# Window attention by head pair over the four token tiles, its values split once per pair

## The edit

The units come in another order: pair by pair, and for each pair the four token tiles. The values of a pair's four tiles go to the four quarters of one PSUM bank (two banks alternate by pair), and ScalarE and VectorE take the high and low parts of 512 tokens at once, after the fourth tile. TensorE waits for `values_read` only at a pair's first tile, for the pair two before it.

```diff
-    UNITS2 = [(i, p) for i in range(NT) for p in range(Q_HEADS2 // 2)]
+    UNITS2 = [(i, p) for p in range(Q_HEADS2 // 2) for i in range(NT)]
...
                     pe.wait_ge(s["probs_t_copied"], u + 1)
-                    if u >= 2:
-                        pe.wait_ge(s["values_read"], u - 1)
+                    if i == 0 and p >= 2:
+                        pe.wait_ge(s["values_read"], p - 1)
                     for h in range(2):
                         for j in range(n):
-                            mm(ps[HD * h:HD * h + HD, 6 + u % 2, 0:P], vt2[:, max(i - 1, 0) + j, kv:kv + HD],
+                            mm(ps[HD * h:HD * h + HD, 6 + p % 2, i * P:i * P + P], vt2[:, max(i - 1, 0) + j, kv:kv + HD],
                                pt2[:, u % 2, h, j * P:j * P + P], j == 0, j == n - 1,
                                "values" if (h == 1 and j == n - 1) else None)
...
                     u = x - 4
-                    if u >= 0:
-                        i, p = UNITS2[u]
+                    if u >= 0 and u % NT == NT - 1:
+                        p = u // NT
                         act.wait_ge(s["values"], u + 1)
-                        act.activation(oh2[:, p, i * P:i * P + P], ps[:, 6 + u % 2, 0:P], ACT.Copy)\
-                           .then_inc(s["hi_ready"], 1)
+                        act.activation(oh2[:, p, :], ps[:, 6 + p % 2, :], ACT.Copy).then_inc(s["hi_ready"], 1)
...
-                def low_part(u):
-                    i, p = UNITS2[u]
-                    dve.wait_ge(s["hi_ready"], KD + u + 1)
-                    dve.tensor_tensor(ol2[:, p, i * P:i * P + P], ps[:, 6 + u % 2, 0:P],
-                                      oh2[:, p, i * P:i * P + P].bitcast(F32), ALU.subtract).then_inc(s["values_read"], 1)
+                def low_part(p):
+                    dve.wait_ge(s["hi_ready"], KD + p + 1)
+                    dve.tensor_tensor(ol2[:, p, :], ps[:, 6 + p % 2, :], oh2[:, p, :].bitcast(F32), ALU.subtract)\
+                       .then_inc(s["values_read"], 1)
...
-                    if u >= 5:
-                        low_part(u - 5)
+                    if u >= 5 and (u - 5) % NT == NT - 1:
+                        low_part((u - 5) // NT)
                 barrier()
```

## The computation

```python
SEQ, HEAD_DIM, N_Q_HEADS, N_KV_HEADS, WINDOW, BLOCK = 512, 64, 16, 2, 128, 128
...
    qb = q.reshape(B, NB, BLOCK, N_KV_HEADS, GROUP, HEAD_DIM)
    ...
    kb, vb = band(k), band(v)          # each block sees itself and the block before it
    scores = jnp.einsum('bnqhgd,bnjhd->bnhgqj', qb, kb).astype(jnp.float32) * (HEAD_DIM ** -0.5)
    ...
    valid = (kpos <= qpos) & (kpos > qpos - WINDOW) & (kpos >= 0)
    scores = jnp.where(valid[None, :, None, None], scores, NEG_INF)
    ...
    probs = jax.nn.softmax(jnp.concatenate([scores, sink], axis=-1), axis=-1)[..., :-1]
    out = jnp.einsum('bnhgqj,bnjhd->bnqhgd', probs.astype(vb.dtype), vb)
    return out.reshape(B, S, ATTN_WIDTH)
...
    merged = jax.nn.sigmoid(g_rnn) * (y_rnn @ w_br_rnn) + jax.nn.sigmoid(g_attn) * (y_attn @ w_br_attn)
```

## Where the time went without the edit

| what | value |
|---|---|
| median of three runs | 2918.8 us |
| profiled execution | 2918.67 us, span 2916.9 us |
| granted TensorE clock, mean | 0.957 of full speed |
| TensorE matmul, busy | 2654.1 us (91%) |
| VectorE, busy | 1211.5 us (42%) |
| ScalarE, busy | 1116.3 us (38%) |
| first layer's window attention, 880 to 900 us | in 20 us: TensorE 19.05, VectorE 18.65, ScalarE 19.22 us busy |

### Profiler output for the unedited kernel

The page is one execution under the profiler, slowest core; times in us unless marked ns, Lnnn a source line. Parts: engine busy times, 40 slices in busy tenths (PEclk is TensorE's granted clock), DMA queues, the critical chain, the costliest instruction groups (busy, mean ns, idle before and its releaser), DMA issues.

```text
span 2916.9 us, 30849 instructions
## 1 busy us (share of the span) xinstructions
PE 2654.1 (91%) x12190; PEld 2135.9 (73%) x12190; DVE 1211.5 (42%) x1851; ACT 1116.3 (38%) x1792; POOL 823.9 (28%) x350
## 2 busy tenths in 40 slices
PE   6888999999889989889899999989987998999996
PEld 5577787777756867677787887757776777787875
DVE  1776447777467046424331010484265243410113
ACT  2234325666437245234332132464263233422221
POOL 3120010000220444332244444302433331344442
PEclk9899989999989999999999999999998999999998
DMA  5142238899410323223223333201222331223231
GB/s 180 45 123 73 69 124 289 316 352 334 142 58 1 108 73 89 77 88 100 64 89 112 92 94 94 73 23 51 82 84 80 101 108 52 73 94 116 87 101 58
DMA packets 220031, 318.57 MB, mean 109 GB/s; under 512 B 17136, under 2 KB 175984, under 8 KB 219760
## 3 DMA queue, kind: packets, MB, share of 16 engines
q1 hardware_dynamic: 201136, 284.00, 30.7%
q10 hardware_dynamic: 16592, 24.72, 2.6%
q0 software_dynamic: 2160, 7.89, 0.7%
HBM read 300.81 MB, written 15.75 MB: 109 GB/s over the span
## 4 chain that ended last, share of the span: by engine, by line
PE 70%; DVE 12%; PEld 7%; ACT 4%; issue 4%; DMA 1%; ACTq 1%; PEldq 1%; DVEq 1%; POOL 0%
PE ps L594 65%; PEld ps L594 6%; PE ps L606 2%; PE ps L726 2%; DVE rows L1800 1%; ACT w_hi L1250 1%; DVE stats L1806 1%; DVE t L2238 1%; DMA rows<-in_x 1%; DVE stats L1807 1%; DVE pair_l L2045 1%; ACTq L1237 1%; DVE vbuf L2227 1%; DVE yl L2233 1%; DVE xc L1906 0%
## 5 line engine op out<-in xcount | busy, mean ns | idle before, releaser
L568 POOL TENSOR_TENSOR w_lo<-w_raw,w_hi 128x1024 fp32r<-128x1024 f32 x331 | 812.0, 2468 | 1693.7 <-ACT w_hi L1250 1693.7
L594 PE MATMUL ps<-x_hi,w_hi 128*128 128x512 f32 (+1 forms) x1624 | 648.2, 399 | 31.7 <-DVEq L1720 12.0
L594 PE MATMUL ps<-x_lo,w_hi 128*128 128x512 f32 (+1 forms) x1624 | 640.6, 394 | 0.0
L594 PE MATMUL ps<-x_hi,w_lo 128*128 128x512 f32 (+1 forms) x1624 | 639.6, 394 | 0.0
L1250 ACT ACTIVATE w_hi<-w_raw 128x1024 fp32r<-128x1024 f32 x331 | 337.0, 1052 | 448.1 <-PE ps L594 438.2
L594 PEld LDWEIGHTS ps<-x_hi,w_hi 128*128 128x128 f32 (+1 forms) x1624 | 308.0, 190 | 108.8 <-POOL w_lo L568 22.4
L594 PEld LDWEIGHTS ps<-x_lo,w_hi 128*128 128x128 f32 (+1 forms) x1624 | 307.8, 190 | 70.5
L594 PEld LDWEIGHTS ps<-x_hi,w_lo 128*128 128x128 f32 (+1 forms) x1624 | 308.2, 190 | 67.9 <-issue 1.0
L2045 DVE TENSOR_TENSOR pair_l<-pair_raw,pair_h 128x2048 fp32r<-128x2048 f32 x84 | 189.8, 2287 | 47.1 <-ACT pair_h L1463 47.0
L2281 DVE TENSOR_TENSOR fhd<-fsg,ps 128x512 f32<-128x512 f32 x44 | 30.1, 687 | 386.9 <-PE ps L594 386.8
L1463 ACT ACTIVATE pair_h<-pair_raw 128x2048 fp32r<-128x2048 f32 x84 | 157.7, 1909 | 3.5 <-ACT yb L1478 2.8
(11 more groups left out here) (389 smaller groups left out, 4285.4 us busy)
## 6 DMA issues: line engine op xcount, KB each, us to landing
w_raw<-in_w_in SPq DMA_DIRECT2D x100, 512.0 KB, 3.8
w_raw<-in_ffn_wi SPq DMA_DIRECT2D x88, 512.0 KB, 3.6
pair_raw<-in_w_gate SPq DMA_DIRECT2D x56, 512.0 KB, 5.9
pair_raw<-in_w_up SPq DMA_DIRECT2D x56, 512.0 KB, 7.1
pair_raw<-in_w_down SPq DMA_DIRECT2D x56, 512.0 KB, 6.4
w_raw<-in_ffn_wo SPq DMA_DIRECT2D x44, 512.0 KB, 3.6
w_raw<-in_w_out SPq DMA_DIRECT2D x24, 512.0 KB, 3.9
kv_raw<-in_ckv_w SPq DMA_DIRECT2D x20, 512.0 KB, 4.4
```

What stands on the lines that cost most here:

```text
L568: pool.tensor_tensor(w_lo[:, slot, :], w_raw[:, slot, :], w_hi[:, slot, :].bitcast(F32), ALU.subtract).then_inc(lo_done, 1)
L594: ins = pe.matmul(o, a, b, start=first, stop=last)
```

## Forecast, written ahead of the run

No engine alone but a two-unit loop of 4.45 us was taken to bound the window stage; about 8.9 us per pair, 0.6 more than before, over 8 pairs x 2 layers made 10 us slower: 2928 us, range 2914 to 2936.

## Timing with the edit

The kernel needs nearly the same time, 0.16% more.

The changed kernel takes 2922.3 us (median of 20 runs, 2919.38 to 2928.96), against 2918.28 us for the kernel before (20 runs). The ratio is 1.0016, 95% interval 1.001 to 1.0022: slower, by about 4.7 us (0.0016 x 2918.28; the two medians lie 4.0 us apart). The profiled execution's span went from 2916.9 to 2922.7 us.

What follows compares the result with a forecast made beforehand.

Steps and rivals of the forecast that it cites:

- its sum: Window-attention stage: 8 pairs x 2 layers x 0.6 us, 10 us slower in all.
- The likeliest case of the forecast: Whole kernel: slower by over 0.2%, chance 0.60.
- the case that had 0.27: Whole kernel: time within 0.2% of the kernel before, chance 0.27.
- narrow units that stand apart gain little: Window stage: each narrow unit among three wide ones; a pair takes 8.6 us instead of 8.3.
- The loop said to set the pace: Window stage: exponentials, division, transposes, scores, mask and maximum, spanning two units, 4.45 us; the change leaves it.
- the second loop: Window stage: values waiting for the low part of two units before, about as long as the first; the change cuts it.
- the first loop: Window stage: exponentials and division to transposes, scores, mask and maximum, 4.45 us over two units; halving lies outside it.
- the odd units are all wide: Window stage: the loop skips every other unit, so odd units need nearly two full turns per four units, 8.6 us.
- The wide passes on the way: ScalarE's wide high part and VectorE's wide low part before an odd unit's mask: 0.3 to 0.4 us per pair.
- Start and drain roughly cancel: Stage ends: the last halving is 0.7 us longer, but the last values no longer wait for a low part.
- Saving instructions gains nothing here: 24 of 32 halvings per layer removed, about 0.45 us per pair on both engines, mostly time they would otherwise wait.

Runs made afterwards that it cites:

- both with the alternating place: Narrow unit first in even pairs, second in odd: in the changed kernel, ratio 1.0017; in the kernel before in pair order, old halving, ratio 1.0026.
- the one with couples: Kernel before, old halving, two pairs taken together: both narrow units first, then the six wide ones; 65.3 and 64.9 us, ratio 1.0013.

## Afterwards

### Why the prediction was right, and where its sum was too large

The main cause is the order of the units. Putting the new order alone into the kernel before took the stage, from its first maximum to its last, from 63.8 to 66.3 us and from 63.5 to 66.3 us in the two layers, and the kernel to 1.003 of its time (1.0018 to 1.0042). That is 2.5 and 2.8 us of the 3.7 and 4.2 us that the whole change cost there. Counted to the first work after the barrier, the two stages together lost 7.0 us with the order alone (1.8 of it in the drains, where the granted clock was lower) and 7.0 us with the whole change. The new halving alone (high and low parts once for four units, in the old order) took the stage to 64.8 and 65.2 us, and the kernel's ratio of 1.0004 (0.9995 to 1.0013) is no measurable difference. Both together: 67.5 and 67.7 us, ratio 1.0016 (1.001 to 1.0022).

The direction was right and the time lies in the range, but the range was wide (2914 to 2936 us), and the size was about half of what was forecast: some 10 us slower was forecast and about 4.7 us measured. The likeliest case of the forecast, slower by over 0.2% (0.60), didn't come; 0.16% lies in the case that had 0.27.

**Slower, because narrow units that stand apart gain little: right.** The forecast had 8.6 us for a pair by the order alone, and the run with the order alone took 8.60 us. Eight narrow units in a row took 12.7 us, 1.59 each, 0.63 less than a wide one at 2.22 (the first of them at a granted clock of 0.50 to 0.60; the last, at 1.00, came 1.45 and 1.57 us apart, so 1.59 is rather too much). One among three wide ones saves 0.29 us (four wide units 8.89, the pair 8.60). Eight times the difference, 8 x 0.34 = 2.7 us per layer, is about what the order cost. That the 8.6 was met so closely is luck in part: the forecast took it as nearly two turns of 4.45 us in a kernel without the wait for the low part, and the run with the order alone still has that wait (TensorE's values stood 4.6 us for it between 876 and 926 us), and its chain of waits leads through it.

**The loop said to set the pace: not shown before the change, shown after it.** The forecast took the even 2.22 us of the kernel before as half of a loop over two units (exponentials, division, transposes, scores, mask), added up to 4.45 us from start to start, with a second loop, the values' wait for the low part, about as long. Where the work repeats, starts two units apart lie 4.45 us apart along any path, so that sum can't tell which loop binds. The chain of waits of the kernel before lies on TensorE alone, with 0.10 to 0.12 us per unit in the wait for the low part, so on the second loop. The change cuts that one and the first stays, as forecast: in the changed kernel the transposes wait 4.6 us for ScalarE's division between 876 and 926 us, and half of its chain is one turn of the first loop, in 4.18 us; the other half takes 4.62 us, with the wide passes on it. With the new halving alone, three wide units without a wide pass between them took 6.57 us against 6.67; by that run's chain of waits it is then the exponentials, the division and the transposes, the first loop, that lie close behind.

**The reason given for the order's cost, that the odd units are all wide: too narrow.** The forecast said that the loop of two units makes two chains and that the all-wide one sets the pace; then a narrow unit that falls on both chains in turn should free both. It didn't: alternating its place gave 8.69 us per pair instead of 8.60. The wide units before and after a single narrow one are two apart and stayed nearly as far apart as wide units two apart before (4.41 and 4.45 us measured, against 4.45), on whichever chain it stands. Each engine takes the units in order, which ties the chains together: by the chain of waits of the kernel before, a wide unit costs TensorE alone 2.11 us (scores 0.86, values 0.66, transposes 0.59). That a chain that gets ahead therefore soon stands behind the other's wide units is a reading that no run tested by itself. With two narrow units side by side the wide neighbours came 0.4 us nearer.

**The wide passes on the way: right in kind, too large in size.** The forecast put 0.3 to 0.4 us per pair on ScalarE's wide high part and VectorE's wide low part in front of an odd unit's mask. The chain of waits of the changed kernel runs through both, but the mask would have waited for its scores nearly as long anyway: they end 0.2 us before the wide low part lets it start, and the pair took 8.79 us against 8.60 with the order alone, 0.19 us. This is the term that was mis-sized: a pair costs 0.5 us more than before instead of 0.6 (8.79 - (3 x 2.22 + 1.59) = 0.54). Over 16 pairs that is 1 us of the 5 by which the sum was too large; what follows holds most of the rest. That the low part by itself can be moved off the path wasn't shown: three units later it held back the values instead, and the pair stayed at 8.81 us.

**Start and drain roughly cancel: nearly.** From the last maximum to VectorE's first work after the barrier the kernel before takes 8.1 us in both layers (922.1 to 930.2), the changed one 7.7 us (926.6 to 934.3), a gain of 0.4 us per layer. The first layer's stage ends 3.2 us later after its first maximum than before (934.29 - 859.10 against 930.22 - 858.27), the second 3.8 us (2000.48 - 1925.10 against 1992.80 - 1921.22): 7.0 us in all, not 10.

**The rest is outside the stage and stays open.** The whole profiled execution lost 5.8 us, 1.2 less than the stage, and the runs 4.7 us (2.9 to 6.4). From the end of the second stage on, the changed kernel took 922.2 us, the other 924.1 (2922.7 - 2000.5 and 2916.9 - 1992.8). The mean granted clock was 0.957 to 0.961 in the 20 runs of the changed kernel, and 0.953 to 0.959 in 24 runs of the kernel before, taken beside the experiments. So the difference doesn't stand in one execution alone, but what raises the clock wasn't tested.

**Saving instructions gains nothing here: right.** ScalarE's passes went from 32 of 261 ns to 8 of 580 ns, VectorE's from 32 of 284 ns to 8 of 692 ns, in sum 3.6 and 3.5 us less in the first layer (8.2 - 4.6 and 9.0 - 5.5). The engines' busy time in that stage fell by less, 1.9 us (64.09 to 62.21) and 2.1 us (61.21 to 59.07), since the small passes partly overlap their neighbours in the timeline. Neither that nor the wait cut at the values made the pace faster: with the halving alone four wide units took 9.02 us, against 8.89. The Trainium skill, "Perfetto Trace Analysis", section "Optimizing Scalar/DVE Operations", says that larger operations can help throughput where the engine is saturated, and that otherwise, "If Scalar/Vector aren't saturated, but are causing bubbles on other engines, breaking up instructions may allow work to be completed sooner." The trace fits the second half: the one long pass cost the pace 0.13 us per four units, net of the wait that was cut. The first half isn't borne out here: ScalarE was busy 19.22 and VectorE 18.65 of 20 us before, and the larger passes gained no throughput.

### What to carry to other kernels

In a software pipeline that looks a fixed number of units ahead, a cheap unit among dear ones can save much less than its own saving: here one or two side by side gave back about half (0.29 and 0.33 us each) of what each of eight in a row did (0.63). Before regrouping an order for the sake of fewer instructions, follow the chain of waits once around and see whether the instructions saved are on it; starts that add up to the period don't show it, for they do so along any path. When a long pass replaces short ones, look where in the engine's order it lands: moving it away can make another wait of the same length.

### What the runs showed of the hardware

With the order alone, TensorE ran the drain of the stage at a lower granted clock: a mean of 0.70 from 930.3 to 934.3 us and 0.65 from 1994.5 to 1999 us, so for most of that time at the lower of its two levels (1.2 and 2.4 GHz), where the kernel before had 1.00 from 926 to 928 and 0.97 from 928 to 930.2 us. Just before, from 925.4 to 928 us, the clock was 1.00 and TensorE was busy 1.71 of 2.6 us. The value matmuls of one unit took 1.13 us in the drain instead of 0.66, and the way from the last maximum to the work after the barrier took 9.0 us instead of 8.1. In the profiles of the other seven kernels the clock of the drain was 0.97 to 1.00 and this way took 7.5 to 8.1 us. By this longer drain the order alone, with less time from first to last maximum than the changed kernel, lost as much in the stage. Between 876 and 926 us, where the pairs were measured, the granted clock was 1.00 in the kernel before, the changed one, both with the alternating place, the one with the order alone and the one with couples, so the pace per pair isn't a matter of the clock. The start of the stage is another matter. In the kernel before the granted clock was 0.50 from 858 to 862 us and 0.60 from 862 to 866, after 6 us in which TensorE was busy 1.97 us, and 1.00 from 866 us on; the kernel with the order alone had 0.63 from 858 to 862 us and 1.00 from then on. So the first five of the eight narrow units of the kernel before (maxima up to 864.14) ran at or near the lower level.
